# Delta-rule loop written out and overlapped across head pairs, its inverse summed in PSUM, and four modulation rows computed at four column positions

### Which function is being tuned?

```
mod = silu(cond) @ w_ada[l] + b_ada[l]      # 6 rows of 1024: sh1, sc1, gt1, sh2, sc2, gt2
# DeltaNet, per head, direction d (forward, backward) and group g:
gc = cumsum(g);  decay = exp(gc_i - gc_j) on and below the diagonal
A = strict_lower(beta_i * (k_i . k_j) * decay) + I
T = inverse(A)                               # triangular
v_new = T (beta * (v - exp(gc) k S0))        # S0: given state for the latent group, 0 for context
o = exp(gc) q S0 + (q k^T * decay) v_new
S = exp(gc_last) S0 + k^T (exp(gc_last - gc) v_new)     # returned for the context group
out = rmsnorm_per_head(o_fwd + o_bwd) * norm_g * silu(z)
```

### Which lines change?

- The loop is written out over the four pairs. The next pair's preparation (`turn`, `decay`, `state`, `gram` on PE; `tokens`, `clamp`, `decays`, `betas` on ACT; `carry`, `merge`, `first`, `attn_` on DVE) stands inside the levels of the present pair, in fixed places of each engine's program. `kqv` and `hc`, and POOL's copies that filled them, are gone; engines read `qkv` and `GT` directly. Tiles that live across pairs have four buffers.
- Preparation is rearranged: the causal mask is added as -1e30 to the decay sums by a product in PSUM (`negR`), the clamp runs on ACT (Relu) before the exponential, beta is applied to the decays of both directions and their sum is multiplied once with k k^T. State products stand early, and `carry` makes both the values' right side and the state's part of o from them.
- The inverse and its transpose stay in one PSUM bank per head. `start` writes I by a one-pass product and adds S; right products add to the bank. One DVE operation per head and level (`masked`, 128x512 from PSUM) makes both factors; POOL masks A instead (`AM`, three buffers); T is a plain copy on ACT.
- Modulation rows: a unit holds 128 inputs for 512 columns of all four rows. Four products with a stationary operand of 128x32 (`condW`: the two conditions 16 times over) write partitions 0-31, 32-63, 64-95 and 96-127 of one bank, eight units add up, and DVE takes 128x512 once per two pairs.
- One mean, power and product for all heads (`ms`, `rs`, `y`) after the loop; in the loop o is multiplied by the gate (`gate_o`). The product `y` stands after attention on DVE; PE waits for it before the second branch's transposes, ACT before its first copy of transposes.

The diff, cut to its core:

```diff
-                with sp.Fori(0, 4) as i:
-                    for q in range(4):
-                        rows(u_adb[l] + q, wa, 0, i * 256 + (2 + q) * D, i, KC, 256, 4)
+                wm = A["w_ada"][l].rearrange("(k p) (m n) -> p k m n", p=P, m=6)
+                for j in range(U_ADB):
+                    u = u_adb[l] + j
+                    load(u, wm[:, j % KC, 2:6, 512 * (j // KC):512 * (j // KC) + 512], unit(u).rearrange("p (m n) -> p m n", m=4))
...
+                def evac_t(i, v, s):
+                    act.wait_ge(dn_p.sem, dn_p.at("a%d_%d" % (v, s), l, i))
+                    odn.inc(AC(TM[s], ps[:, 2 * s, 0:256].rearrange("p (g k) -> p g k", g=G), ACT.Copy), "T%d_%d" % (v, s))
...
+                def start(i, s):
+                    b = 2 * s + 1
+                    pe.wait_ge(dh_v.sem, dh_v.at("S%d" % s, l, i))
+                    pe.wait_ge(dn_v.sem, dn_v.at("XF%d" % s, l, i - 1))
+                    mm(ps[:, b, :], idR[:, :], idR[:, :].rearrange("p (o k) -> p o k", o=1).to_broadcast([P, 4, P]),
+                       start=True, stop=True)
+                    for g in range(G):
+                        mm(ps[:, b, g * P:(g + 1) * P], MM[s][:, g], ident, start=False, stop=True, skip_group_check=True)
+                    odx.inc(mm(ps[:, b, 256:512], ident, MM[s].rearrange("p g k -> p (g k)"), start=False, stop=True,
+                               skip_group_check=True), "X%d" % s)
+
+                def left(i, v, s):
...
+                    for g in range(G):
+                        ins = mm(ps[:, 2 * s, g * P:(g + 1) * P], AM[s][v % 3][:, g], EE[s][:, 0, g], start=True, stop=True)
...
+                def right(i, v, s):
+                    b, last = 2 * s + 1, v == LEVELS - 1
+                    pe.wait_ge(dn_a.sem, dn_a.at("T%d_%d" % (v, s), l, i))
+                    for g in range(G):
+                        if not last:
+                            mm(ps[:, b, g * P:(g + 1) * P], EE[s][:, 1, g], TM[s][:, g], start=False, stop=True,
+                               skip_group_check=True)
+                        ins = mm(ps[:, b, (2 + g) * P:(3 + g) * P], TM[s][:, g], EE[s][:, 1, g], start=False,
+                                 stop=True, skip_group_check=True)
...
-                        for k in range(KC):
-                            ins = mm(ps[0:2, 6 + q % 2, 0:256], condT[:, k], unit(u)[:, 256 * k:256 * k + 256],
-                                     start=(k == 0), stop=(k == KC - 1))
+                    for m in range(4):
+                        ins = mm(ps[32 * m:32 * m + 32, 7, :], condW[:, k], unit(u)[:, 512 * m:512 * m + 512],
+                                 start=(k == 0), stop=(k == KC - 1), tile_position=(0, 32 * m))
...
+                for i in range(4):
+                    n = i + 1
                     for v in lv:
...
+                        left(i, v, 0)
+                        left(i, v, 1)
+                        if n < 4:
+                            if v == 1:
+                                turn(n, 0)
+                                decay(n, 0)
+                            elif v == 2:
+                                state(n, 0)
+                            elif v == 3:
+                                gram(n, 0)
+                            elif v == 4:
+                                turn(n, 1)
+                                decay(n, 1)
+                            elif v == 5:
+                                state(n, 1)
+                            elif v == 6:
+                                gram(n, 1)
+                        right(i, v, 0)
+                        right(i, v, 1)
+                        if v < 5:
+                            rows_(i, v - 1)
+                    values(i, 0)
+                    if n < 4:
+                        start(n, 0)
+                    values(i, 1)
+                    if n < 4:
+                        start(n, 1)
+                    outputs(i, 0)
+                    outputs(i, 1)
...
+                def masked(i, v, s):
...
+                    odn.inc(TT(EE[s].rearrange("p d g k -> p (d g) k"), ps[:, 2 * s + 1, :].rearrange("p (a k) -> p a k", k=P),
+                               lev[:, (LEVELS + v - 1) * P:(LEVELS + v) * P].rearrange("p (o k) -> p o k", o=1)
+                               .to_broadcast([P, 4, P]), ALU.mult), "E%d_%d" % (v, s))
...
+                dve.wait_ge(dy_g.sem, dy_g.at("rs", l))
+                own(dt_v, "z1", l, 3)
+                for g in range(G):
+                    zz = tok[:, g, T_Z:T_Z + D].rearrange("p (h v) -> p h v", h=DH)
+                    ody.inc(TT(zz, zz, ors.rearrange("p (h g o) -> p h g o", g=G, o=1)[:, :, g].to_broadcast([P, DH, P]), ALU.mult), "y")
```

More of the change, by code:

```diff
@@ L311, in program @@
         ada_v = steps("ada_dve", 1, [("row", 4), "mod"])
-        adb_v = steps("adb_dve", 4, ["r%d" % q for q in range(4)])
+        adb_v = steps("adb_dve", 2, ["row"])
         adm_v = steps("gains_dve", 1, [("mod", 3)])
@@ L653, in attn_masks @@
[L653 to L656, removed]
+                            if v == 1:
+                                pool.wait_ge(dh_v.sem, dh_v.at("A%d" % s, l, i))
+                                pool.wait_ge(s_lev, 16 * (l + 1))
+                            pool.wait_ge(dn_p.sem, dn_p.at("a%d_%d" % (v - 3, s), l, i) if v > 3 else
+                                         dn_p.at("a%d_%d" % (v + 3, s), l, i - 1))
@@ L1144, in _ @@
+                for s in range(2):
+                    turn(0, s)
+                    decay(0, s)
+                    state(0, s)
+                    gram(0, s)
+                for s in range(2):
+                    start(0, s)
+                for i in range(4):
+                    n = i + 1
                     for v in lv:
-                        def left(s, b):
+                        left(i, v, 0)
+                        left(i, v, 1)
+                        if n < 4:
                             if v == 1:
-                                pe.wait_ge(dn_a.sem, dn_a.at("tok%d" % s, l, i))
-                            pe.wait_ge(dn_v.sem, dn_v.at("E%d_%d" % (v, s), l, i))
-                            for g in range(G):
-                                ins = mm(ps[:, b, g * P:(g + 1) * P], MM[s][:, 1, g], XX[s][:, 0, 0, g], start=True, stop=True)
-                            odn.inc(ins, "a%d_%d" % (v, s))
@@ L1182, in _ @@
-                    each(values)
-                    rest_(2)
-                    def out(s, b):
-                        pe.wait_ge(dn_a.sem, dn_a.at("VN%d" % s, l, i))
-                        pe.wait_ge(dn_g.sem, dn_g.at("EM%d" % s, l, i))
-                        for g in range(G):
-                            for d in range(2):
-                                ins = mm(ps[:, b + 2, g * P:(g + 1) * P], attn[s][:, d, g], VN[s][:, d, g],
-                                         start=(d == 0), stop=(d == 1))
-                        odn.inc(ins, "O%d" % s)
@@ new lines, in merge @@
+                def merge(i, s):
+                    h, x = 2 * i + s, 2 * (i % 2) + s
+                    dve.wait_ge(dh_a.sem, dh_a.at("M%d" % s, l, i))
+                    for g in range(G):
+                        ohd.inc(STT(MM[s][:, g], ET[s][:, 1, g], GT[:, h, 4, 1, g:g + 1], MM[s][:, g], ALU.mult, ALU.add), "M%d" % s)
+                    dve.wait_ge(dh_p.sem, dh_p.at("G%d" % s, l, i))
+                    own(dh_v, "M%d" % s, l, i)
+                    dve.wait_ge(dn_g.sem, dn_g.at("AM%d_%d" % (LEVELS - 1, s), l, i - 2) if i > 1 else
+                                dn_g.at("AM%d_1" % (LEVELS - 1), l, -1))
+                    ohd.inc(TT(AA[x], MM[s], pair(1), ALU.mult), "A%d" % s)
```

608 lines of the change are left out of this document (321 added, 287 removed).

### What does the profiler show before the change?

The page is one execution under the profiler, slowest core; times in us unless marked ns, Lnnn a source line. Parts: engine busy times, 40 slices in busy tenths (PEclk is TensorE's granted clock), DMA queues, the critical chain, the costliest instruction groups (busy, mean ns, idle before and its releaser), DMA issues.

```text
span 2568.7 us, 33466 instructions
## 1 busy us (share of the span) xinstructions
PE 2298.4 (89%) x11956; PEld 1886.9 (73%) x11956; DVE 1774.8 (69%) x2153; ACT 1185.7 (46%) x1147; POOL 210.1 (8%) x267
## 2 busy tenths in 40 slices
PE   6999888788997899988868699999999998999994
PEld 5988656567997798756557587877777786878782
DVE  6576677564545677677654587888878887878783
ACT  4443111342333454311152376666666666667671
POOL 1020323100001012132210000000000000000000
PEclk8999999898998799999989699999999999999997
DMA  7445332152553554522224199999989898999891
GB/s 252 147 163 164 101 102 69 41 164 98 169 183 132 187 174 151 175 70 69 86 84 137 66 354 333 328 335 329 333 306 336 317 361 300 340 330 342 316 361 69
DMA packets 276942, 537.74 MB, mean 209 GB/s; under 512 B 9420, under 2 KB 89356, under 8 KB 276804
## 3 DMA queue, kind: packets, MB, share of 16 engines
q1 hardware_dynamic: 273124, 526.10, 58.7%
q0 software_dynamic: 3680, 9.80, 1.2%
HBM read 532.19 MB, written 3.67 MB: 209 GB/s over the span
## 4 chain that ended last, share of the span: by engine, by line
PE 70%; issue 14%; DVE 9%; DMA 3%; ACT 3%; POOL 1%; DVEq 0%; ACTq 0%; SPq 0%; POOLq 0%
PE ps L976 31%; PE ps L979 16%; PE ps L1035 6%; PE ps L1132 4%; ACT wsp L422 2%; PE ps L958 2%; DVE wsp L427 2%; DVE dnx L1656 2%; DMA ring<-in_w_e_down 1%; DMA ring<-in_w_ada 1%; PE ps L1162 1%; PE ps L1020 1%; PE ps L1332 1%; PE ps L1343 1%; PE ps L1163 1%
## 5 line engine op out<-in xcount | busy, mean ns | idle before, releaser
L427 DVE TENSOR_TENSOR wsp<-ring,wsp 128x2048 fp32r<-128x2048 f32 x469 | 1062.6, 2288 | 239.2 <-ACT wsp L422 238.0
L422 ACT ACTIVATE wsp<-ring 128x2048 fp32r<-128x2048 f32 x469 | 891.8, 1915 | 361.2 <-PE ps L979 212.0
L976 PE MATMUL ps<-wsp,hT 128*128 128x512 f32 (+1 forms) x3456 | 798.5, 380 | 64.8 <-ACT wsp L422 53.5
L976 PEld LDWEIGHTS ps<-wsp,hT 128*128 128x128 f32 x3456 | 615.6, 194 | 188.3 <-issue 40.1
L979 PE MATMUL ps<-wsp,hT 128*128 128x512 f32 (+1 forms) x1728 | 410.5, 371 | 1.9 <-DVE wsp L427 1.6
L979 PEld LDWEIGHTS ps<-wsp,hT 128*128 128x128 f32 x1728 | 303.5, 190 | 62.0 <-DVE wsp L427 7.6
L976 PE MATMUL ps<-wsp,fT 128*128 128x512 f32 x1072 | 270.6, 397 | 22.0 <-ACT wsp L422 20.6
L976 PEld LDWEIGHTS ps<-wsp,fT 128*128 128x128 f32 x1072 | 204.4, 192 | 66.3 <-issue 22.3
L979 PE MATMUL ps<-wsp,fT 128*128 128x512 f32 x536 | 142.9, 392 | 0.5 <-DVE wsp L427 0.5
L1035 PE MATMUL ps<-hT,wsp 128*128 128x256 f32 x1152 | 143.0, 287 | 0.0
L1035 PEld LDWEIGHTS ps<-hT,wsp 128*128 128x128 f32 x1152 | 142.1, 196 | 0.0
(11 more groups left out here) (268 smaller groups left out, 2066.4 us busy)
## 6 DMA issues: line engine op xcount, KB each, us to landing
ring<-in_w_e_gate SPq DMA_DIRECT2D x112, 1024.0 KB, 7.1
ring<-in_w_e_up SPq DMA_DIRECT2D x112, 1024.0 KB, 7.1
ring<-in_w_e_down SPq DMA_DIRECT2D x112, 1024.0 KB, 6.4
ring<-in_w_in SPq DMA_DIRECT2D x60, 1024.0 KB, 5.4
ring<-in_w_ada SPq DMA_DIRECT2D x48, 1024.0 KB, 5.3
ring<-in_w_ff_gate SPq DMA_DIRECT2D x11, 1024.0 KB, 5.3
ring<-in_w_ff_up SPq DMA_DIRECT2D x11, 1024.0 KB, 5.4
ring<-in_w_ff_down SPq DMA_DIRECT2D x11, 1024.0 KB, 5.6
```

The costliest lines, as they stand in the source:

```text
L422: act.activation(part(u, 0), unit(u), ACT.Copy).then_inc(unit_hi, 1)
L427: dve.tensor_tensor(part(u, 1), unit(u), part(u, 0).bitcast(F32), ALU.subtract).then_inc(unit_lo, 1)
L976: mm(o, (hi, lo)[x], part(u, 0)[:, c:c + wide], start=(first and x == 0), stop=False)
```

### What were the times without the change?

| | |
|---|---|
| median of three runs | 2570.4 us (2567.88 to 2583.9) |
| profiled execution, first to last instruction | 2568.7 us |
| granted TensorE clock, mean | 0.948 |
| PE busy, matmuls (weight loads) | 2298.4 us, 89% (1886.9 us, 73%) |
| DVE, ACT, POOL busy | 1774.8 us 69%, 1185.7 us 46%, 210.1 us 8% |
| delta loop, layer 0 and layer 1 | 258.8 to 475.5 us and 1071.5 to 1286.3 us |
| moved by DMA | 537.74 MB, 209 GB/s over the span |

### Faster or slower?

New time over old: 0.9561, so faster.

Four runs of the changed kernel took 2458.44 us in the median (2455.43 to 2463.72), against 2569.84 of the kernel before on the same chip: ratio 0.9561, 95% interval 0.9535 to 0.9588. The profiled execution spans 2459.0 us, 109.7 less than before. The loop gave all of that and 4 us more: counted from POOL's first instruction for the loop to its first query copy for attention, layer 0 went from 219.8 us to 160.9, layer 1 from 217.9 to 162.9 (58.9 and 55.0). What was forecast was 2477, in a range of 2427 to 2530. Of the six runs of one version further down, the one with the states moved alone, one took 3275.67 us at a granted clock of 0.64 (the others had 0.943 to 0.945) and is left out of that version's median.

What follows compares the result with a forecast made beforehand. PE headed the loop's chain of waits: 40.3 of a trip's 54.0 us were its queue, 13.7 waits. Saving 82.1 - 16R a layer, 46.9 at R 2.2 and 93.8 in all, gave 2475, plus 1.7: 2477 us, range 2427 to 2530.

Steps and rivals of the forecast that it cites:

- The bill of 30.8 + 4R: Loop trip before the last: 28.3 us of PE work plus 2.5 of waits, plus four units of modulation rows at R each.
- R: Cost of one unit of modulation rows to PE's queue: taken as 2.2 us, between 0.9 and 3.55.
- The tail: End of a trip: over 10 us there would prove the walk wrong; the state's copy on ACT was to end it.
- the rival of all four side by side: Modulation rows: all four column tiles run at once, R 0.9, saving 67.7 us a layer, total 2435; chance 18%.
- Mean and power 0.9 us: End of the last trip, before POOL's first copy for attention: the norm's mean and power take 0.9 us.
- the last trip: Fourth trip, no next head to prepare: levels 17.9 + 4R, then 9.3 to POOL's first attention copy, so 27.2 + 4R.
- The first left product at 273.8: Before the first trip: levels start near 273.8 against 272.74 before; with hand-overs, 1.1 us more per layer.
- the walk: Step-by-step timing of levels, trips and loop start from the old loop's durations; may be off by 1 us a trip.
- At no cost: Outside the trips' bill: the one norm's two DVE products (2.3 us) after attention, extra constants and unrolling add no time.
- no overlap at all: Modulation rows: the tiled products run one after another, R 3.55, saving 25.3 us a layer, total 2520; chance 25%.
- the head not hidden: Next pair's preparation delays the trip: up to 7 us a trip, 21 a layer, total 2519; chance 8%.
- slower tiled products: Modulation rows: each tiled instruction takes four times 0.444, a unit 14.2 us, 145 lost a layer, total 2860; chance 4%.

### Why was the prediction right, and what in it was mis-sized?

**The mechanism was right: PE's queue sets a trip.** The bill of 30.8 + 4R with the measured R of 1.09 gives 35.2 us; measured are 35.6, 35.1 and 35.1, by the first left products of the first, second and fourth trip:

```profile
273.66 0.68 PE L1216 MATMUL ps<-dnx 128*128 128x128 f32 x4
...
309.26 1.13 PE L1216 MATMUL ps<-dnx 128*128 128x128 f32 x8 [0.70 <-DVE dnx L1759]
...
379.45 1.13 PE L1216 MATMUL ps<-dnx 128*128 128x128 f32 x8 [0.70 <-DVE dnx L1759]
```

PE's waits were 1.2 instead of 2.5, its own work 1.3 more than billed. E took 0.690 us (L1737) with POOL's masks at 0.769 beside it, where 0.68 was forecast; T on ACT 0.384 against 0.38; one table load a layer. The tail from the start of the last level's right products (300.25) to the next left product (309.26) is 9.0 us, as bounded; what ended it is DVE's last step on o (L1759), not the state's copy on ACT.

**The term that was mis-sized is R**, taken as 2.2 between 0.9 and 3.55. It is 1.09: the rival of all four side by side. The reason given for 2.2, that the two instructions of one product stand next to each other and hold back those of the next position, fell: the first four start together. 32 units of 1.11 less make 35.5 us. By the Trainium skill (TensorE: Matmul & The Clock Gate, Part 3) a packed group takes one matmul's span and about 4 ns for each further tile. The trace agrees once a product's two instructions are counted as two such spans (0.99 us for the eight, against 2 x 0.444). The Trainium skill's TensorEngine Tiling (Array Packing) page, Tiling Modes, says that a change of mode drains the engine. A unit's two changes cost 0.20 us here where 0.34 was put on them. Whether that is a drain is not shown: the 0.1 before a unit also stands ahead of the rows of before in the new loop, from 280.91 plus 0.222 to 281.23.

```profile
280.91 0.39 PE L1225 MATMUL ps<-dnx 128*128 128x128 f32 x2
```

**Other terms were too low, and gave some of it back.** *Mean and power 0.9 us* in the last trip: the power over 16 columns alone took 3.83, and attention stood behind it (2.94 in the runs that have it behind the query copies). It took 0.72 over two columns, the row that the estimate went by; the trace of before also had 3.61 for eight (L629), which was not looked for. POOL's rows in layer 0:

```profile
409.17 0.73 POOL L656 DMA_DIRECT2D o_s_out<-dnx  x1 [0.58 <-ACT dnx L836]
410.33 3.83 POOL L676 TENSOR_TENSOR small<-small 128x16 f32<-128x16 f32 x1 [0.44 <-DVE small L1819]
414.13 0.39 POOL L683 COPY wba<-tok 128x256 f32 x1
```

So the last trip is 34.7 us, not 31.6, in each layer. *The first left product at 273.8*: it came at 273.66, but everything ahead of the loop ran 2.5 us earlier in this execution, so it is 2.3 late. While PE waits for the states its granted clock is 0.50, the 1.2 GHz level, and it stays at 0.53 for the first products after it:

```profile
258.50:262.70 4.20, 0.00 (x0) 0.00 (x0) 0.00 (x0) 3.75 (x8) 0.00 (x0) 0.50 0.59 169
262.80:266.30 3.50, 3.50 (x8) 2.51 (x8) 1.33 (x5) 0.00 (x0) 0.00 (x0) 0.53 0.00 0
266.30:273.70 7.40, 5.97 (x36) 4.81 (x35) 5.95 (x16) 2.96 (x8) 2.84 (x4) 1.00 0.01 2
```

PE had stood still for 1.1 and 1.0 us shortly before, and the clock was at 0.54 ahead of this wait too; it rises only after PE has worked on. State and Gram products of head 0 took 2.08 and 1.74 and those of head 1 1.03 each, all priced at full clock in the walk:

```profile
262.78 2.08 PE L1194 MATMUL ps<-dnx,qreg 128*128 128x256 f32 x4 [4.30 <-DMA dnx<-in_state]
264.65 1.74 PE L1185 MATMUL ps<-qreg 128*128 128x256 f32 x4
...
267.85 1.03 PE L1194 MATMUL ps<-dnx,qreg 128*128 128x256 f32 x4
```

With the states late PE has work without a wait from 258.5 to 263.8, and the clock is up for what follows:

```profile
262.70:272.80 10.10, 6.51 (x36) 5.09 (x35) 6.46 (x18) 4.86 (x12) 2.53 (x3) 1.00 0.09 25
```

In layer 1 the same start takes 2.0 us more (first left product 22.4 after POOL's first load, against 20.4). That belongs to this execution: in the second profile of the changed kernel the two starts take 20.6 and 19.3. *Layer 1's old loop*, taken as long as layer 0's, was 1.9 shorter.

The sum: 2477, less 35.5 for R, plus 2 x 2.3 for the start, 2 x 3.1 for the power, 2.0 for layer 1's start in this execution, 1.9 for its old loop, is 2456; the profiled execution, with the same 1.7 between span and median, stands at 2461. The remaining 4 to 5 us are outside the loops: 2.5 fewer ahead of the first, 0.5 more between them, 6.2 more behind the second, in small pieces up to the last expert. They are within what two executions of one kernel differ by (the stretch of layer 1 was 162.9 and 159.8 in two profiles of the changed kernel), and no run here settles them.

**At no cost** held for the norm's product, nearly: PE waits 0.3 us a layer for it (L1862 of DVE) between the two branches' transposes. The unrolled code shows no stall that the profile could put on it.

**Of the rivals**, no overlap at all (3.55) is what one position shows; the head not hidden was priced at up to 7 us a trip and costs 4.4 with the preparation behind the outputs; slower tiled products are excluded by the unit's 1.06.

**Part of the nearness is luck.** R alone put the forecast 35 us too high. The start, the power and layer 1, some 15 too low together, hid a part of that, and 19 are left. The rival that was right about R, and had a chance of 18%, stands at 2435, 23 off on the other side.

### What carries over to other kernels?

A run of instructions on the chain of waits is worth only what the next chain leaves of it: ask which other engine ends at the same moment, as DVE did with PE's rows here, and look at the clock behind the wait that comes in its place. When two parts of a change each remove what hides the other, doing one alone shows little (31 us each), and both together far more than the sum (111). Where an engine's queue has no waits left, its bill per trip is the forecast, and the errors sit at the two ends of the loop: price every small operation there from a row of its own size.

### What did the runs show of the hardware?

fp32 products with a stationary operand of 32 columns, at four column positions, run fully side by side: 3.55, 1.84 and 0.99 us for the same eight instructions at one, two and four positions, 0.20 us in all on the two changes between these and full-width products. POOL's power took 0.72 us for two columns, 3.61 for eight, 3.83 or 2.94 for 16. A wait of 4.3 us on PE at the head of the loop cost 1.8 more behind it (2.08 and 1.74 against 1.03 each), with the granted clock at 0.53. A wait of 5.2 us in the old loop with the tiled rows was followed by 6.9 us at 0.51, 0.76 and 0.56 in three trips.
